# Hybrid mLSTM and stick-breaking layer on eight cores: the first norm of the first token half in half rows, with its scale multiplications on VectorE alone

**Trace summary.** How to read it: one execution, slowest core, us unless ns; L and a number is a source line. 1 busy time by engine, 2 the same in 40 slices (tenths; PEclk the granted TensorE clock), 3 DMA queues, 4 the chain that set the end, 5 groups by cost and what they waited for, 6 DMA issues and landing times.

```text
span 1283.8 us, 14243 instructions; the slowest of 8 cores (1274.5 to 1283.8 us)
## 1 busy us (share of the span) xinstructions
PE 1243.6 (97%) x5709; PEld 1031.6 (80%) x5709; DVE 716.2 (56%) x781; ACT 474.7 (37%) x620; POOL 457.0 (36%) x290
## 2 busy tenths in 40 slices
PE   6999999999999999999998999999999999999995
PEld 5888888888888888888877888988888788778884
DVE  4744454536354544545457329971145646689877
ACT  4524232332323232423234233610034344548763
POOL 4446272635445454637254443401131312100001
PEclk9999999999999999999998888889999999999998
DMA  8412021211111211112040031114044655598994
GB/s 247 151 63 69 30 82 31 69 50 50 50 50 50 65 37 64 50 50 82 17 120 28 1 102 51 33 34 151 23 149 143 195 173 171 180 336 288 345 311 146
DMA packets 32213, 139.11 MB, mean 108 GB/s; under 512 B 4102, under 2 KB 4486, under 8 KB 24980
## 3 DMA queue, kind: packets, MB, share of 16 engines
q1 hardware_dynamic: 30836, 133.39, 32.4%
q10 hardware_dynamic: 1312, 4.81, 1.1%
HBM read 137.61 MB, written 0.52 MB: 108 GB/s over the span
## 4 chain that ended last, share of the span: by engine, by line
PE 89%; DVE 5%; POOL 1%; ACT 1%; issue 1%; DMA 1%; DVEq 0%; ACTq 0%
PE banks L388 14%; PE banks L390 14%; PE banks L389 14%; PE banks L889 10%; PE banks L891 10%; PE banks L890 10%; PE banks L382 6%; PE banks L384 3%; PE banks L1448 2%; POOL segments L225 1%; PE banks L1501 1%; PE banks L1456 1%; PE banks L1677 1%; PE banks L1636 1%; PE banks L1095 1%
## 5 line engine op out<-in xcount | busy, mean ns | idle before, releaser
L964 DVE SCALAR_TENSOR_TENSOR x_and_later<-banks,x_and_later 128x512 f32<-128x512 f32 x176 | 121.4, 690 | 96.4 <-PE banks L390 96.2
L225 POOL TENSOR_TENSOR segments<-raw,segments 128x1024 fp32r<-128x1024 f32 x32 | 83.8, 2629 | 237.1 <-ACT segments L220 237.1
L573 POOL TENSOR_TENSOR segments<-sums,segments 128x512 fp32r<-128x512 f32 x80 | 111.4, 1398 | 111.6 <-ACT segments L566 111.6
L388 PE MATMUL banks<-mixer_parts 128*128 128x512 f32 x352 | 137.0, 389 | 0.9 <-issue 0.9
L390 PE MATMUL banks<-mixer_parts 128*128 128x512 f32 x352 | 136.9, 389 | 0.0
L389 PE MATMUL banks<-mixer_parts 128*128 128x512 f32 x352 | 136.9, 389 | 0.0
L889 PE MATMUL banks<-x_transposed,segments 128*128 128x512 f32 x320 | 124.5, 389 | 0.0
L890 PE MATMUL banks<-x_transposed,segments 128*128 128x512 f32 x320 | 124.5, 389 | 0.0
L891 PE MATMUL banks<-x_transposed,segments 128*128 128x512 f32 x320 | 124.5, 389 | 0.0
L220 ACT CAST segments<-raw 128x1024 fp32r<-128x1024 f32 x57 | 59.2, 1048 | 146.9 <-DMA raw<-in_w_split 98.5
L586 POOL TENSOR_TENSOR mixer_parts<-mixer,mixer_parts 128x1024 fp32r<-128x1024 f32 x22 | 52.8, 2398 | 169.9 <-ACT mixer_parts L582 169.9
(11 more groups left out here) (263 smaller groups left out, 2632.2 us busy)
## 6 DMA issues: line engine op xcount, KB each, us to landing
mixer<-in_w_own SPq DMA_DIRECT2D x36, 1024.0 KB, 12.1
raw<-in_w_split SPq DMA_DIRECT2D x57, 512.0 KB, 4.1
raw<-in_w_ffn SPq DMA_DIRECT2D x40, 512.0 KB, 4.2
own_weights<-in_w_own SPq DMA_DIRECT2D x12, 1024.0 KB, 12.3
mixer<-in_w_ffn SPq DMA_DIRECT2D x22, 512.0 KB, 4.6
raw<-in_w_own SPq DMA_DIRECT2D x6, 1024.0 KB, 12.8
x_and_later<-in_x_nat ACTq DMA_DIRECT2D x2, 2048.0 KB, 7.7
x_and_later<-in_x_t SPq DMA_DIRECT2D x7, 512.0 KB, 14.1
```

Of the source, the lines that this page charges most:

```text
L225: nc.gpsimd.tensor_tensor(lo, raw[n % 2], hi, ALU.subtract).then_inc(w_split, 1)
L388: nc.tensor.matmul(ps, lh, rh, start=start, stop=False)
L573: nc.gpsimd.tensor_tensor(lo, src, hi, ALU.subtract).then_inc(sem("f_split"), 1)
L964: nc.vector.scalar_tensor_tensor(out=xs, in0=down_ps(o), scalar=0.5 / ALPHA, in1=xs, op0=ALU.mult, op1=ALU.add).then_inc(sem("f_down_evac" ...
```

**Starting point.**

- median of 3 runs: 1311.03 us
- the three runs: 1311.03, 1324.74, 1286.86 us
- the profiled execution's own time: 1285.62 us
- its span (core 5, the slowest; others from 1274.5 us): 1283.8 us
- TensorE matmul busy: 1243.6 us, 97%
- VectorE busy: 716.2 us, 56%
- ScalarE busy: 474.7 us, 37%
- GpSimd busy: 457.0 us, 36%
- share of the chain that ended last: TensorE 89%, VectorE 5%, GpSimd 1%, ScalarE 1%
- mean of one `evac` (L964, VectorE, 128x512 out of a bank): 690 ns

**Reference program.**

```python
x = layer_norm(DEEPNORM_ALPHA * x + 0.5 * swiglu(x, ffn_wg[i, 0], ffn_wu[i, 0], ffn_wd[i, 0]),
               ln_g[i, 0], ln_b[i, 0])
mix = token_mix(x, w_in[i], b_in[i], ...)      # first: proj = x @ w_in + b_in, split into q, k, v, gates
x = layer_norm(DEEPNORM_ALPHA * x + mix, ln_g[i, 1], ln_b[i, 1])
# ... second SwiGLU, per-layer input embedding, two more norms

def layer_norm(x, g, b):
    mu = jnp.mean(xf, axis=-1, keepdims=True)
    var = jnp.mean(jnp.square(xf - mu), axis=-1, keepdims=True)
    return (xf - mu) * lax.rsqrt(var + LN_EPS) * g + b
```

**Patch.** ScalarE normalises tiles 0 to 3 in two rounds, the first 512 features of each of the four tiles and then the other 512. VectorE multiplies the scale into all eight half tiles; GpSimd's scale multiplications of tiles 0 and 1 are gone. The first four halves stand between the last `evac`s; the second four, and the first `t_lo`, stand ahead of the last `evac`. TensorE's transpose groups 0 to 3 wait for four half tiles, groups 4 to 7 for eight. GpSimd's offset additions wait in addition until VectorE has done all of its ten multiplications, those of tiles 6 and 7 included.

```diff
--- before.py
+++ after.py
@@ -998,17 +998,24 @@
             i = FI - 1
             for tt in range(TT):
                 evac(i, 2 * tt)
-                if tt == TT - 1:
-                    ln_gain(dve, 2)
-                    ln_gain(dve, 3)
+                if tt == 6:
+                    ln_gain(dve, 0, HALVES[0])
+                if tt == 7:
+                    ln_gain(dve, 3, HALVES[0])
+                    for n in range(4):
+                        ln_gain(dve, n, HALVES[1])
+                    t_lo(dve, range(1))
                 evac(i, 2 * tt + 1)
+                if tt == 6:
+                    ln_gain(dve, 1, HALVES[0])
+                    ln_gain(dve, 2, HALVES[0])
                 if 1 <= tt <= 4:
                     ln_stats(dve, tt - 1)
                 if tt == 4:
                     ln_variance(dve, 0)
                 if tt == 5:
                     ln_inverse(dve, 0)
-            t_lo(dve, range(2))
+            t_lo(dve, range(1, 2))
             ln_stats(dve, 4)
             ln_stats(dve, 5)
             t_lo(dve, range(2, 4))
@@ -1054,27 +1061,35 @@
             nc.vector.scalar_tensor_tensor(out=shift[:, t4], in0=mv[:, t4, 0], scalar=-1.0, in1=rstd[:, t4],
                                            op0=ALU.mult, op1=ALU.mult).then_inc(sem("ln_rstd"), 1)
 
-        def ln_normal(act, tt):
+        ALL = slice(0, D)
+
+        def ln_order(tt, c):
+
+            return tt + 5 if tt >= 4 else tt + 1 + 4 * (c.start // HALF)
+
+        def ln_normal(act, tt, c=ALL):
 
             act.wait_ge(sem("ln_rstd"), 2 * (tt // 4) + 2)
-            nc.scalar.activation(X[:, tt, :], X[:, tt, :], ACT.Identity, bias=shift[:, tt:tt + 1],
+            nc.scalar.activation(X[:, tt, c], X[:, tt, c], ACT.Identity, bias=shift[:, tt:tt + 1],
                                  scale=rstd[:, tt:tt + 1]).then_inc(sem("ln_n"), 1)
 
-        def ln_gain(dve, tt):
-
-            dve.wait_ge(sem("ln_n"), tt + 1)
+        def ln_gain(dve, tt, c=ALL):
+
+            dve.wait_ge(sem("ln_n"), ln_order(tt, c))
             dve.wait_ge(sem("ln_gb_in"), 32)
-            nc.vector.tensor_tensor(X[:, tt, :], X[:, tt, :], lng_t, ALU.mult).then_inc(sem("ln_g"), 1)
+            nc.vector.tensor_tensor(X[:, tt, c], X[:, tt, c], lng_t[:, c], ALU.mult).then_inc(sem("ln_g"), 1)
 
         def ln_gain_pool(pool, tt):
 
-            pool.wait_ge(sem("ln_n"), tt + 1)
+            pool.wait_ge(sem("ln_n"), ln_order(tt, ALL))
             pool.wait_ge(sem("ln_gb_in"), 32)
             nc.gpsimd.tensor_tensor(X[:, tt, :], X[:, tt, :], lng_t, ALU.mult).then_inc(sem("ln_g_p"), 1)
 
         def ln_offset(pool, h):
 
             pool.wait_ge(sem("ln_tr"), 8 * h + 8)
+
+            pool.wait_ge(sem("ln_g"), 10)
             for tt in range(4 * h, 4 * h + 4):
                 nc.gpsimd.tensor_tensor(X[:, tt, :], X[:, tt, :], lnb_t, ALU.add).then_inc(sem("ln_y_p"), 1)
 
@@ -1082,8 +1097,11 @@
 
             for g in groups:
                 h, k = g // 8, g % 8
-                pe.wait_ge(sem("ln_g"), 2 * h + 2)
-                pe.wait_ge(sem("ln_g_p"), 2 * h + 2)
+                if h:
+                    pe.wait_ge(sem("ln_g"), 10)
+                    pe.wait_ge(sem("ln_g_p"), 2)
+                else:
+                    pe.wait_ge(sem("ln_g"), 4 * (k // 4) + 4)
                 if g >= 4:
 
                     pe.wait_ge(sem("ln_tr_lo"), g - 3)
@@ -2169,7 +2187,7 @@
             ffn_pool(pool, lambda: start_pool(pool))
             for n in range(B_V0, B_V0 + 4):
                 lo_mix(pool, n)
-            for tt in (0, 1, 4, 5):
+            for tt in (4, 5):
                 ln_gain_pool(pool, tt)
             ln_offset(pool, 0)
             select_pool(pool)
@@ -2258,8 +2276,9 @@
             for n in range(B_V0, B_V0 + 4):
                 hi_mix(act, n)
             ln_root(act, 0)
-            for tt in range(4):
-                ln_normal(act, tt)
+            for c in HALVES:
+                for tt in range(4):
+                    ln_normal(act, tt, c)
             t_hi(act, range(6))
             ln_root(act, 1)
             ln_normal(act, 4)
```

**Effect.** The edit saved 0.65% of the run time.

| | before | changed |
|---|---|---|
| median | 1300.49 us (4 runs, 1286.86 to 1324.74) | 1277.62 us (4 runs, 1277.25 to 1279.23) |
| ratio to the kernel before | 1 | 0.9935, 95% interval 0.9918 to 0.9953 |
| profiled execution | 1285.62 us | 1277.45 us |
| its slowest core | core 5, 1283.8 us | core 7, 1275.7 us |

By the ratio the change is worth 0.65%, about 8.3 us of 1287. Forecast were 3.5 us, 0.3%, and a time of 1307 us in a range from 1280, which the measured 1277.62 us lies just under.

What follows compares the result with a forecast made beforehand. TensorE, 97% busy with 89% of the chain of waits, was taken as the bound; 2.3 us at the first hole and 1.2 us at the second made 3.5 us, 1307 us expected from a median of 1311.03, range 1280 to 1321 us.

Steps and rivals of the forecast that it cites:

- the second term: TensorE's hole at 709.39 before transpose group 8 closes, as offsets wait and VectorE's last two tiles speed up: 1.2 us.
- The first term: TensorE's hole after the SwiGLU: transposes start 3.4 us earlier, the value projection 2.3 us earlier, as VectorE bounds it.
- 676.0 us plus 4.7 us: VectorE's evacuations and first four half-tile multiplications, from 676.0 for about 4.7 us; transposes then start near 680.9.
- The strongest way to the other side: Half tiles cost 1.1 us each without GpSimd; the projection starts 2 us later than before, time near 1312 us.
- The 2.27 us of a whole tile: VectorE's multiplication time per full tile beside GpSimd, 4.54 us over two; half of it gave the 1.1 us.

**Why the prediction had the direction right and the size wrong.**

The prediction was: 3.5 us less, 2.3 us of them from an earlier value projection and 1.2 us from a hole ahead of transpose group 8 that closes. The comparison gives a ratio of 0.9935 (0.9918 to 0.9953), 8.3 us, and 0.9943 (0.9925 to 0.9961) on another chip, 7.3 us. Cores without a stretch at 0.81 of the full clock (undisturbed cores, below: mean granted clock 0.98 or more) fell on that chip from a median of 1280.4 to 1274.9 us, by 5.5 us.

**The main cause** is the wait that was put on GpSimd's offset additions. Without it they run beside VectorE's multiplications of tiles 6 and 7, which then take 6.5 us, and TensorE idles 3.1 us ahead of the transposes of the second token half (group 8); with it they take 2.36 us and nothing idles. In the kernel before with this wait alone, the stage from the last SwiGLU matmul to the end of the value projection fell from 61.8 to 57.4 us, 4.4 us; in the changed kernel with it taken out, it rose from 55.15 to 59.7 us, 4.6 us. That is two thirds of the 6.6 us by which the stage shrank. The rest comes in two steps: with the scale multiplications on VectorE alone as well, but in whole rows, the stage was 55.8 us, and half rows brought it to 55.15. (All are medians over undisturbed cores, save the 59.7 us over all eight, none of which had the stretch by then.)

**The step that failed** is the second term, the hole ahead of group 8, priced at 1.2 us where it is 4.5. That the hole would close, and by which wait, was right. The 1.2 us were read from a row of the slowest core, core 5, where the hole was 1.16 us. That core is not like the others: from 694 to 844 us its clock was granted at 0.81, TensorE came late to the hole, and VectorE had caught up. On the six cores without that stretch the hole was 3.1 us. Another 1.5 us stand behind the hole, for which the prediction had no term: the sixteen transposes took 3.4 us instead of 1.9, at a clock that had fallen to the lower level. The Trainium skill, "TensorE: Matmul & The Clock Gate", Part 1, says that an idle array falls back to 1.2 GHz, and that a peak-current limit can set a third state at 13/16 of the full clock for a whole die. The trace agrees on both levels, with the half clock behind a hole of 3.1 us in five of six cores and 0.81 on cores 4 and 5; it differs in that in this profile cores 4 and 5 had the latter and cores 6 and 7 of their die did not.

**The first term came out near.** Forecast were transposes 3.4 us and the projection 2.3 us earlier; they came 3.0 and 1.9 us earlier after the last SwiGLU matmul. (676.0 us plus 4.7 us is 680.7 and not 680.9, which changes nothing.) VectorE did bound it, as was said: TensorE waits 2.4 us for its second low part. A half tile took VectorE 0.62 us (0.65 forecast). ScalarE's took 0.72 us (5.76 us over eight; 0.6 forecast), still ahead of VectorE.

**What the prediction did not have** is that TensorE's hole changes what comes behind it. With matmuls that nobody reads in both holes of the kernel before, the clock stayed at 1.0 in all eight cores and the transposes took 1.97 us both times. But this is a smaller part than it looks: the undisturbed cores' median span was 1278.8 us, and 1278.7 in the kernel before. Behind the first hole (ahead of the transposes of the first half) the projection waits for ScalarE's and VectorE's parts at either clock (2.93 against 3.17 us from the first transpose), so that only some 1.5 us behind the second hole are gained, and the whole stage shrank by 1.3 us, from 61.8 to 60.5. Most of the gain needs the idle time itself to go.

**The strongest way to the other side**, half tiles at 1.1 us even without GpSimd, did not occur. The 2.27 us of a whole tile were GpSimd's doing, and they were a mean of two unlike tiles: on core 3 the first took 1.27 us and the second 3.35. With GpSimd idle a tile took 1.18 us (2.36 over two), beside it 2.27 to 3.25 in the mean of two. The Trainium skill, "SBUF — State Buffer", section "SBUF: two separate sides", calls the port pair that VectorE and GpSimd share an exclusive lock for a whole instruction, also for a VectorE operation with two SBUF inputs beside a GpSimd operation that reads SBUF. The trace agrees: on core 3 of the kernel before, GpSimd's first two offset additions ended at 704.10 and 707.38 us, and VectorE's two tiles at 705.18 and 708.46, each 1.08 us behind one of them; the 1.18 us a tile became 3.24.

**Half rows** brought little. With whole rows, all else as changed, undisturbed cores had a median of 1273.4 us, as with half rows (1273.2 and 1274.9 in two measurements), and the stage was 0.6 us longer. The first hole was 3.1 us (median) and the clock at half behind it in seven of eight cores, but VectorE has the same work to do until its second low part. With half rows and transposes that wait for all eight of them, the stage rose from 54.9 to 56.7 us and the time from 1279.6 to 1282.0 us (medians, same chip); the ratios, 0.9943 and 0.9956, have intervals that overlap.

**What stays open** is what the 0.81 stretch adds. The 8.3 us first measured and the 7.3 us of the second chip agree within their intervals, and on the second chip no core had the stretch in either kernel; there the 7.3 us are the slowest core's and the 5.5 us the middle core's. The slowest core of the profile before did have it; its stage took 65.7 us, 4 us more than the others'. On the chip that shows it often, the kernel before had the mean clock of a core with the stretch (0.97 or less) in 158 of 208 core records, with the offsets' wait alone 60 of 72, with whole rows 32 of 64, with the offsets free 24 of 80, with the holes filled 14 of 56. In the profiles it began 3 to 8 us behind the end of a stretch at half clock: at 691 to 694 us, or, where there was none behind the first hole, at 797 or 1160 us. One core, with whole rows, had it from 691 us on without such a stretch of its own, though its neighbour had one. On the second chip the half clock came without it. So the half clock isn't shown to be its cause, and whether the changed kernel would have it on the chip that shows it was not run.

The level was missed too: 1307 us was taken from the median of 1311.03 us, though one of the three runs was at 1286.86 us and the profiled execution at 1285.62 us. From there 3.5 us less is 1283 us, inside the range that began at 1280; the 3.3 us missing from the second term, and the rest of the 8.3, brought the time under it.

**What to carry to other kernels.**

Read a short hole on more than one core, and the granted clock beside it, before pricing it: a slower TensorE hides a wait that its neighbours pay in full. When two engines share one path to SBUF, an operation nobody waits for should be held back until the one that TensorE waits for is done; here one wait on GpSimd gave 4.5 us of the stage at no cost that shows (in the changed kernel its offsets ended about where they had, and nothing near them waited). Look at what stands behind a hole of a few microseconds as well as at the hole.

**What the runs showed of the hardware that was not expected.**

TensorE's clock fell to its lower level behind idle times of 3 to 5 us, but not in every core (core 0 of before ran its transposes behind a hole of 3.15 us in 1.97 us), and stayed there for 3.4 or 6.8 us. In three of the eight cores of the changed kernel it also fell behind two short waits, of 0.6 to 1.8 us and 2.4 us, with sixteen transposes between them, and the way from the first value matmul to the second half's transposes then took 19.8 us instead of 18.2. A third, longer state at 0.81 lasted some 160 us, broken by short returns to half clock, or until the kernel ended. It came in both cores of a neighbouring pair, their starts within 0.3 us of each other, in some profiles in both pairs of a die, on one chip in most runs and on another in none. Its cost differed by place: from 1159 to 1163 us on, in the changed kernel with the offsets free, it made the spans of four cores 1287.9 to 1291.8 us, where the others had 1276.0 to 1280.2; from 694 us on it cost them about 5 us.
